# Dividing the softmax by its sums inside the transposes of the probabilities

### Which function is being tuned?

```python
def gqa_core(q, k, v):
    s = jnp.einsum('bqkgd,bnkd->bkgqn', q, k).astype(jnp.float32) * (HEAD_DIM ** -0.5)
    p = jax.nn.softmax(s, axis=-1).astype(v.dtype)
    return jnp.einsum('bkgqn,bnkd->bqkgd', p, v)
...
        s_win = (s_win + bias[None].astype(jnp.float32)).reshape(B, B_HEADS, GRID_W, n_win)
        s_ctx = jnp.einsum('bjhd,blhd->bhjl', q_row, k_c).astype(jnp.float32) * scale
        p = jax.nn.softmax(jnp.concatenate([s_win, s_ctx], axis=-1), axis=-1).astype(v_x.dtype)
        p_win = p[..., :n_win].reshape(B, B_HEADS, GRID_W, wr, NA_WIN_COLS)
        p_ctx = p[..., n_win:]
        o = jnp.einsum('bhjrc,brjchd->bjhd', p_win, v_win) + jnp.einsum('bhjl,blhd->bjhd', p_ctx, v_c)
```

### Which lines change?

The scaled `PR` is no longer written. VectorE writes the identity scaled by the reciprocals, one 128x128 matrix for each head and each 128 queries, into a new tile `DIAG`. TensorE turns the unscaled `PR` with a plain matmul that has `DIAG` as its moving operand, where a transpose with the identity stood. The order on each engine and the semaphores stay as they were.

```diff
+        DIAG = at("DIAG", -(-kb * 1024 // 32) * 32 / 1024, [P, 2, 2, 2, P])
...
                         for t in range(4):
                             if stream == LAT:
-                                src = P * t
+                                src, qt = P * t, 0
                             else:
                                 kt, qt = divmod(t, 2)
                                 src = S * qt + P * kt
-                            ins = nc.tensor.transpose(turned[g][:, P * t:P * t + P], PR[:, n % 2, g, src:src + P], ident)
+                            ins = mm(turned[g][:, P * t:P * t + P], PR[:, n % 2, g, src:src + P],
+                                     DIAG[:, n % 2, g, qt, :], start=True, stop=True)
                         ins.then_inc(turned_full[layer], 1)
...
                     link(v.reciprocal(small["ri"][:, lo:hi], small["rs"][:, lo:hi]))
                     for g in range(2):
-                        if pairs[p][2] == LAT:
-                            x = PR[:, n % 2, g, :]
-                            ins = v.tensor_scalar(x, x, small["ri"][:, lo + g:lo + g + 1], None, ALU.mult)
-                        else:
-                            for qt in range(2):
-                                x = PR[:, n % 2, g, S * qt:S * qt + S]
-                                c = lo + 2 * qt + g
-                                ins = v.tensor_scalar(x, x, small["ri"][:, c:c + 1], None, ALU.mult)
+                        for qt in range(1 if pairs[p][2] == LAT else 2):
+                            c = lo + 2 * qt + g
+                            ins = v.tensor_scalar(DIAG[:, n % 2, g, qt, :], ident, small["ri"][:, c:c + 1], None, ALU.mult)
                         ins.then_inc(p_ready[layer], 1)
```

More of the change, by code:

```diff
@@ L368, in build @@
             kb += n * 4 / 1024
-        assert kb <= 207, kb
+        DIAG = at("DIAG", -(-kb * 1024 // 32) * 32 / 1024, [P, 2, 2, 2, P])
+        assert kb + 4 <= 207, kb
         late_kb = [56, 64, 88, 96, 104] + [8 * ((len(SLABS) + i) % RING) for i in range(RING)] + [24, 32, 40, 48, 72, 80]
```

### Where does the old version spend its time?

One profiled execution on the slowest core, in us unless ns is written; L12 is line 12 of the kernel. 1 busy time (PEld: TensorE's weight loads), 2 busy tenths in 40 slices (PEclk: granted clock), 3 DMA queues, 4 the chain that ended last, 5 costly groups with the idle time before them and its releaser, 6 DMA issues.

```text
span 2011.4 us, 48068 instructions
## 1 busy us (share of the span) xinstructions
PE 1952.9 (97%) x22212; PEld 1405.0 (70%) x22213; DVE 646.0 (32%) x1116; ACT 459.9 (23%) x766; POOL 438.8 (22%) x145
## 2 busy tenths in 40 slices
PE   5999999999999999999999999999999999999997
PEld 3885788878888887876996566666666666666564
DVE  3247233224665584346453101111111101111112
ACT  4237523243222223437442000000000000000001
POOL 2400344355545546402550000000000000000000
PEclk9999999999999999999999999999999999999999
DMA  8334222224353565211467999999999999999990
GB/s 330 108 135 159 87 94 95 104 106 163 132 207 130 205 245 202 98 43 59 173 270 274 399 402 382 378 389 394 411 383 370 396 396 386 378 386 396 408 379 24
DMA packets 69997, 506.55 MB, mean 252 GB/s; under 512 B 7776, under 2 KB 7904, under 8 KB 9120
## 3 DMA queue, kind: packets, MB, share of 16 engines
q1 hardware_dynamic: 69408, 501.06, 64.1%
q0 software_dynamic: 384, 2.36, 0.3%
HBM read 502.34 MB, written 1.05 MB: 250 GB/s over the span
## 4 chain that ended last, share of the span: by engine, by line
PE 77%; issue 9%; POOL 6%; DMA 3%; ACT 2%; DVE 2%; SPq 0%; DVEq 0%; POOLq 0%; ACTq 0%
PE bank L1311 29%; PE bank L1323 14%; PE bank L856 9%; PE bank L858 9%; PE bank L857 9%; POOL w_lo L524 6%; DMA row_slab<-in_w_mod_rows 2%; DMA slab<-in_w_in 1%; ACT H_NEW L1571 1%; PE pv_bank L1103 1%; PE turned L1085 1%; DVE ROW_OUT L2183 1%; POOL HID_LO L801 1%; PE bank L1297 1%; PE bank L1061 0%
## 5 line engine op out<-in xcount | busy, mean ns | idle before, releaser
L1311 PE MATMUL bank<-moe_slab,HE 128*32 128x256 f32 x10752 | 596.6, 379 | 1.3 <-DVE GT L2314 1.3
L1311 PEld LDWEIGHTS bank<-moe_slab,HE 128*32 128x32 f32 x10752 | 347.1, 110 | 231.0 <-DVE GT L2314 1.8
L524 POOL TENSOR_TENSOR w_lo<-slab,w_hi 128x2048 fp32r<-128x2048 f32 (+2 forms) x88 | 371.3, 4221 | 542.5 <-ACT w_hi L1530 542.4
L856 PE MATMUL bank<-H_HI,w_hi 128*128 128x512 f32 (+1 forms) x880 | 321.7, 366 | 5.5 <-POOL H_LO L769 3.5
L857 PE MATMUL bank<-H_LO,w_hi 128*128 128x512 f32 (+1 forms) x880 | 318.0, 361 | 0.0
L858 PE MATMUL bank<-H_HI,w_lo 128*128 128x512 f32 (+1 forms) x880 | 318.0, 361 | 0.0
L1323 PE MATMUL bank<-moe_slab,GE 128*32 128x256 f32 x4032 | 299.8, 379 | 0.0
L1325 PE MATMUL bank<-moe_slab,GE 128*32 128x256 f32 x1344 | 299.1, 379 | 0.0
L1323 PEld LDWEIGHTS bank<-moe_slab,GE 128*32 128x32 f32 x4032 | 165.8, 110 | 115.4
L818 POOL TENSOR_TENSOR OUT<-OUT,RINVF 128x256 f32<-128x256 f32 x2 | 1.6, 814 | 948.4 <-DVE RINVF L2435 948.4
L1530 ACT ACTIVATE w_hi<-slab 128x2048 fp32r<-128x2048 f32 (+1 forms) x88 | 165.7, 1888 | 151.5 <-PE bank L858 144.9
(11 more groups left out here) (233 smaller groups left out, 2006.0 us busy)
## 6 DMA issues: line engine op xcount, KB each, us to landing
moe_slab<-in_moe_up SPq DMA_DIRECT2D x224, 1024.0 KB, 7.4
moe_slab<-in_moe_w SPq DMA_DIRECT2D x112, 1024.0 KB, 7.2
slab<-in_w_in SPq DMA_DIRECT2D x38, 1024.0 KB, 4.8
slab<-in_ffn_w SPq DMA_DIRECT2D x30, 1024.0 KB, 4.8
row_slab<-in_w_mod_rows SPq DMA_DIRECT2D x28, 1024.0 KB, 6.9
start_slab<-in_w_mod SPq DMA_DIRECT2D x8, 1024.0 KB, 18.1
slab<-in_w_proj SPq DMA_DIRECT2D x8, 1024.0 KB, 4.8
slab<-in_w_out SPq DMA_DIRECT2D x8, 1024.0 KB, 4.9
```

The costliest lines, as they stand in the source:

```text
L524: engine.tensor_tensor(lo, raw, hi.bitcast(F32), ALU.subtract).then_inc(done, 1)
L856: mm(out, lhs[0], rhs[0], start=start, stop=False)
L1311: ins = mm(outs[t // 2][32 * b:32 * b + 32, 256 * (t % 2):256 * (t % 2) + 256], rows[t], w[:, 256 * b:256 * b + 256], start=first and t != ...
```

### What were the times without the change?

| | before |
|---|---|
| median of three runs | 2012.49 us (2007.95 to 2014.19) |
| profiled execution, its own time | 2013.31 us |
| its span | 2011.4 us |
| TensorE busy | 1952.9 us (97%) |
| VectorE busy | 646.0 us (32%) |
| ScalarE busy | 459.9 us (23%) |
| GpSimd busy | 438.8 us (22%) |
| mean granted TensorE clock | 0.99 |

### What was predicted before the run?

The prediction took TensorE to bound the kernel where the change acts: 28 us of added work less 4 us of shortened waits is 24 us more, or 2036 us, between 2026 and 2043.

### Did it help?

The kernel now needs 1.1% more time.

The changed kernel took 2034.01 us, the median of four runs (2030.18 to 2036.67), beside 2010.24 us for the kernel before, four runs again (2007.95 to 2014.19). The ratio is 1.0113, with a 95% interval of 1.0099 to 1.0126: slower by 23.8 us.

What follows compares the result with a forecast made beforehand.

Steps and rivals of the forecast that it cites:

- The main term: Attention turns on TensorE: plain fp32 products instead of transposes add some 0.94 us a step, 28 us over thirty steps.
- the term taken off it: TensorE's waits for scaled probabilities in both attentions, 6.0 us: shorter VectorE scaling can only shorten them, 4 us given back.
- TensorE bounds attention: In both layers' attention TensorE is the limit: groups back to back, busy 85.97 of 90 us in the first.
- The rival: In attention, a ScalarE, VectorE, TensorE loop limits: all 6 us return, about 2008 us; within 0.3% had chance 0.05.
- The price of the product: In attention's turns, an unpaired 128x128 fp32 product takes 0.235 us instead of a transpose's 0.117, some 0.94 us a step.
- The 4 us given back: In attention, VectorE's scaling falls from 0.88 to about 0.5 us a step, returning 4 of 6.0 us of TensorE waits.
- Nothing given back later: What follows attention is bound by TensorE too, so none of the added time returns there.
- the sum: Over thirty attention steps: 28 us added on TensorE less 4 us of waits, 24 us slower, or 2036 us.

### Why was the prediction right?

The prediction was 2036 us, 24 us more than its 2012.5; measured were 2034.01 beside 2010.24, 23.8 us more. The main term was right, the reason for the term taken off it was not. That 24 and 23.8 us agree so closely is partly luck, since the executions of either kernel spread over 6 us and the clock alone moved one stretch by an estimated 3.

**The main cause** is that each 128x128 tile of probabilities is turned by a plain fp32 product, which TensorE runs as two records of about 0.12 us, where a transpose is one, and TensorE is the limit there. TensorE's busy time in the turns rose from 34.1 to 61.5 us over the 240 tiles. The product alone, with the identity and with the old scaling, took 2034.02 us; the old transposes each issued twice took 2032.48 us; and with both operands of the product in fp32r, a coarser type in which it is one record a tile, the kernel was at 2013.28 us. These three stood beside 2009.62 us for the kernel before.

**TensorE bounds attention.** This was read from groups that stand back to back in the timeline, and it held: two steps of the second layer's attention went from 6.21 to 7.96 us, 1.75 us more for 1.92 us of additional work. The rival was a loop through ScalarE, VectorE and TensorE that would have taken the longer turn into idle time and given all 6 us of waits back, for about 2008 us. The measured 2034.01 us excludes that. So does a kernel with VectorE's part alone, in which VectorE writes the scaled identities, the transposes are the old ones, and the division by the sums is left out: 2007.94 us beside 2009.62, ratio 0.9997 (0.9986 to 1.0008), where a loop bound would have given an estimated 8 us or more, up to 0.4 us in each of 30 steps.

**The price of the product.** It was taken from two groups of plain products outside attention: sixteen records of 128 columns in pairs in 1.09 us, and four of 256 columns in 1.10 us. From them came 0.235 us a product and 0.94 us a step; measured were 2.05 us for the eight products of a step against 1.09 for eight transposes, 0.96 us a step. The 28 us of additional work came out as 27.4. The Trainium skill, "FP8 and Floating Point Precision", TensorE Precision Notes, says that true FP32 takes four passes through the array. The rows agree in time, if an fp32r product is one pass: such products on 256 columns start 0.12 us apart (the last section has the rows), which is 0.06 us for 128 columns, and an fp32 product of 128 columns takes about 0.24 us, four times that. The profile shows it as two records and not four.

**The 4 us given back.** The amount was about right (5.0 us less idle time ahead of the turns) and its reason was not. The prediction said that the shorter scaling on VectorE (0.48 us measured, about 0.5 foreseen, instead of 0.88) would shorten TensorE's waits for the probabilities. The idle time ahead of the turns did fall, from 6.5 to 1.5 us. But with the long turn and the old scaling it fell to 2.2 us, and the time was the same; with the short scaling and the short turn it fell only to 5.4 us. The longer turn itself hides VectorE: the old scaling ends 2.58 us behind the start of a turn with short turns and with long ones, but the next turn comes 2.25 us behind it with short ones, held up by the scaling, and 3.04 us behind with long ones. So 4.3 of the 5.0 us come with the longer turn alone, and the 11.1 us of scaling that the change takes from VectorE are worth nothing that can be measured. The prediction also took 0.88 us for 0.5 in every step; that holds for the 24 steps of latent tokens, and the six of context tokens have four scalings of 128x256 for four of 128x128.

**Nothing given back later.** The stretches behind the second attention took 2.2 us less, 1069.6 us. That isn't the change's doing: with the short turns of VectorE's part alone they took 1068.5 us, with doubled transposes 1069.7. The long stretch between the two took 4.2 us more with the same records. The latter is mostly one execution's lower clock (0.93 in the 75 us ahead of the second attention, 0.98 before), since four other kernels, two of them with long turns, had 657.0 to 658.0 us there. The profile's sum is 0.1 + 14.5 + 4.2 + 5.4 - 2.0 - 0.2 = 22.0 us, its span's difference.

**What the sum did not have.** It took 0.94 us for each of the second layer's twelve steps, 11.3 us, and that stretch grew by 5.4 only. TensorE's empty time, which shrank from 6.7 to 4.0 us, gave 2.7 us of the difference; that is part of what the prediction gave back. The rest is the clock: the stretch was granted 0.95 before and 1.00 after, which over 68.7 us is an estimated 3.4 us lost before and not after. The two attentions together grew by 19.9 us, and by an estimated 23.3 at one clock. These are stretches of one execution each; the 23.8 us are of medians.

### What carries over to other kernels?

Count the records on TensorE, not the instructions in the source: an fp32 transpose is one a tile, an fp32 product with the same operands is two (eight in 1.09 us against eight in 2.05 us here), and folding a scale into a transpose turns the one into the other. Where TensorE stands back to back, as in this attention, work saved on another engine is worth only the waits that its end ends, so take those waits and not the busy time as the bound of the gain. And when a change also makes the limiting engine's piece longer, those waits shrink on their own; they can't be credited to the saving as well.

### What did the runs show of the hardware?

**A one-pass product is no faster to turn a tile than a transpose.** With both operands in fp32r, where a product is one record, eight tiles took 1.11 us against 1.09 for eight fp32 transposes, about 0.12 us a tile in both. Products of that type on 256 columns elsewhere in the kernel before also start 0.12 us apart:

```profile
940.86 0.28 PE L858 MATMUL bank<-H_HI,w_lo 128*128 128x256 f32 x1
...
940.98 0.28 PE L856 MATMUL bank<-H_HI,w_hi 128*128 128x256 f32 x1
...
941.10 0.28 PE L857 MATMUL bank<-H_LO,w_hi 128*128 128x256 f32 x1
```

So half the columns save next to nothing there. The eight weight loads of the one-pass turn span 0.97 us, and each lasts 0.19, which leaves 0.11 us from the start of one to the next; that they set the pace is my reading, and no run takes them away.

**A weight load of a transpose is shorter in the record than that of a product of the same tile.** The medians are 140 ns and 192 ns (kernel before and kernel after), and 192 ns in the one-pass product too; doubled transposes stayed at 140 ns, and a turn of sixteen of them was 0.08 us shorter than one of sixteen records of products.

**The granted clock in the second attention.** TensorE stood idle for 1.77 or 1.78 us after the first scores of this stretch in each of the kernels. Behind that, in the kernel before, eight transposes took 1.97 us and the scores 1.73 instead of 1.13 us:

```profile
894.57 1.13 PE L1061 MATMUL bank<-QK 64*128 64x512 f32 x4 [1.77 <-ACT PR L1643]
896.03 1.97 PE L1085 MATMUL turned<-CONST,PR 128*128 128x128 f32 x8 [0.33 <-DVE PR L2085]
897.93 1.73 PE L1061 MATMUL bank<-QK 64*128 64x512 f32 x4
```

Windows there (890.8 to 897.2 us, 897.2 to 903.0) give a granted clock of 0.89 and 0.83, a mean of the two levels of 2.4 and 1.2 GHz. In the changed kernel the same place had 1.00 throughout. The clock fell there with the plain product by the identity too (0.92, 0.82) and with VectorE's part alone (0.91, 0.81), and not with the doubled transposes. In the one-pass kernel it was 1.00 there and 0.90 over the rest of the stretch. It fell, then, with long turns and with short ones, so whether the fuller engine of the changed kernel held it up or chance did is not settled.
